# Fewer expert pairs made between the matmuls of a gate table: 18 early pairs instead of 22

**Profile.** One profiled execution on the slowest core, in us unless ns is written; L12 is line 12 of the kernel. 1 busy time (PEld: TensorE's weight loads), 2 busy tenths in 40 slices (PEclk: granted clock), 3 DMA queues, 4 the chain that ended last, 5 costly groups with the idle time before them and its releaser, 6 DMA issues. The chain is left out here.

```text
span 2935.6 us, 44543 instructions
## 1 busy us (share of the span) xinstructions
PE 2464.9 (84%) x18264; PEld 2383.5 (81%) x18264; DVE 1922.1 (65%) x2982; ACT 1077.7 (37%) x1468; POOL 193.6 (7%) x143
## 2 busy tenths in 40 slices
PE   2657999899999997757999899999996753696997
PEld 2546889899999996657889899999996752586997
DVE  5676977576666665466977575555554899454665
ACT  2223123444444443223123444444443311343453
POOL 0000047000000000000057000000000000000000
PEclk7778999999999998878999999999998876898998
DMA  6442533586666664312533585555554310242452
GB/s 250 137 160 99 176 110 110 185 296 230 228 229 227 223 234 145 101 58 95 179 108 109 193 284 183 182 183 182 183 181 148 108 51 0 72 162 68 158 187 87
DMA packets 132617, 462.24 MB, mean 157 GB/s; under 512 B 14848, under 2 KB 15104, under 8 KB 131840
## 3 DMA queue, kind: packets, MB, share of 16 engines
q1 hardware_dynamic: 131760, 457.84, 46.6%
q10 hardware_dynamic: 720, 2.54, 0.2%
HBM read 447.21 MB, written 13.11 MB: 157 GB/s over the span
## 5 line engine op out<-in xcount | busy, mean ns | idle before, releaser
L294 PE MATMUL banks<-normed_hi,ring_hi 128*128 128x256 f32 x2416 | 695.4, 288 | 136.4 <-DVE normed_lo L333 136.4
L1086 DVE TENSOR_TENSOR ring_lo<-ring,ring_hi 128x1024 fp32r<-128x1024 f32 x424 | 519.1, 1225 | 367.3 <-ACT ring_hi L1045 367.3
L295 PE MATMUL banks<-normed_lo,ring_hi 128*128 128x256 f32 x2416 | 691.3, 286 | 0.0
L296 PE MATMUL banks<-normed_hi,ring_lo 128*128 128x256 f32 x2416 | 691.1, 286 | 0.0
L1045 ACT ACTIVATE ring_hi<-ring 128x1024 fp32r<-128x1024 f32 x424 | 447.1, 1055 | 440.1 <-PE banks L308 274.5
L306 PE MATMUL banks<-work_lo,ring_hi 128*128 128x256 f32 x2048 | 581.3, 284 | 24.8 <-DVE work_lo L1106 24.8
L294 PEld LDWEIGHTS banks<-normed_hi,ring_hi 128*128 128x128 f32 x2416 | 472.3, 195 | 139.5 <-DVE normed_lo L333 139.2
L307 PE MATMUL banks<-work_lo,ring_hi 128*128 128x256 f32 x2048 | 580.9, 284 | 0.0
L308 PE MATMUL banks<-work_lo,ring_lo 128*128 128x256 f32 x2048 | 580.8, 284 | 0.0
L295 PEld LDWEIGHTS banks<-normed_lo,ring_hi 128*128 128x128 f32 x2416 | 472.1, 195 | 0.3
L296 PEld LDWEIGHTS banks<-normed_hi,ring_lo 128*128 128x128 f32 x2416 | 471.7, 195 | 0.0
(11 more groups left out here) (306 smaller groups left out, 2649.8 us busy)
## 6 DMA issues: line engine op xcount, KB each, us to landing
ring<-wstream SPq DMA_DIRECT2D x760, 512.0 KB, 3.3
arena<-wstream SPq DMA_DIRECT2D x56, 512.0 KB, 4.5
spill<-one_hots SPq DMA_DIRECT2D x44, 256.0 KB, 4.2
pool_and_keys<-spill SPq DMA_DIRECT2D x16, 256.0 KB, 3.9
rstd<-spill SPq DMA_DIRECT2D x14, 256.0 KB, 3.8
routes<-spill SPq DMA_DIRECT2D x14, 256.0 KB, 4.0
residual<-xT SPq DMA_DIRECT2D x1, 1024.0 KB, 5.5
arena<-mixconst SPq DMA_DIRECT2D x2, 512.0 KB, 4.6
```

Of the source, the lines that this page charges most:

```text
L294: pe.matmul(dst, w_hi[:, o], hi[:, k, :], start=(k == 0), stop=False)
L295: pe.matmul(dst, w_hi[:, o], lo[:, k, :], start=False, stop=False)
L296: mm = pe.matmul(dst, w_lo[:, o], hi[:, k, :], start=False, stop=(k == KD - 1))
L1086: dve.tensor_tensor(RING_LO[:, i % SLOTS, :], RING[:, i % SLOTS, :], RING_HI[:, i % HIGHS, :].bitcast(F32), ALU.subtract).then_inc(S("spli ...
```

**Old kernel.**

- time, median of 3: 2936.94 us (2936.46 to 2937.8)
- the profiled execution: 2937.38 us, span 2935.6 us
- mean granted TensorE clock: 0.914 of full speed
- TensorE busy: 2464.9 us (84%), 18264 instructions
- VectorE busy: 1922.1 us (65%)
- ScalarE busy: 1077.7 us (37%)
- GpSimd busy: 193.6 us (7%)
- data moved by DMA: 462.24 MB, mean 157 GB/s

**Computes.**

```python
s1 = jnp.einsum('thd,kd->thk', q[..., :half], sub_keys[0])
s2 = jnp.einsum('thd,kd->thk', q[..., half:], sub_keys[1])
v1, i1 = lax.top_k(s1, PEER_TOPK)
v2, i2 = lax.top_k(s2, PEER_TOPK)
cand = v1[..., :, None] + v2[..., None, :]
cidx = i1[..., :, None] * PEER_NKEYS + i2[..., None, :]
top, pos = lax.top_k(cand, PEER_TOPK)        # 16 of 256
eidx = take_along_axis(cidx, pos)
gate = jax.nn.softmax(top, axis=-1)
...
u = expert_u[eidx]
act = jax.nn.gelu(jnp.einsum('td,thkd->thk', h, u))
y = jnp.einsum('thk,thkd->td', gate * act, expert_v[eidx])
```

**Patch.** One constant: AHEAD, the number of pairs of each layer whose first product is made early, goes from 22 to 18. AHEAD_PICK stays 11, so between the gate matmuls 7 pairs are made instead of 11 (112 matmuls instead of 176, over 64 groups). All that is counted from AHEAD follows: four fewer spills and reloads, four more pairs made in full in the expert loop, and the order in which the weight units are streamed.

```diff
-AHEAD = 22
+AHEAD = 18
 AHEAD_PICK = 11
```

**Estimate beforehand.** TensorE was taken to bound the gate table before, VectorE and GpSimd in turn after, and TensorE the expert loop. Per layer 23 - 8 = 15 us, 30 for two: 2937 + 30 = 2967 us, 8 times in 10 between 2953 and 2984.

**After the run.** Slower: a run takes 0.98% more time than it did.

The kernel became slower: 2965.43 us (2964.95 to 2965.74, 4 runs), a ratio of 1.0098 to the kernel before (2936.7 us, the median of the 4 runs it is compared with), with a 95% interval of 1.0081 to 1.0116. The profiled span went from 2935.6 to 2963.2 us, 27.6 us more.

The account below looks back on a forecast made before the run.

Parts of the forecast that it names:

- TensorE sets the pace of the gate table before, by 2.08 us for a group: Gate table before the change: four gate matmuls and 2.75 early ones take TensorE 2.08 us per group, 133 us for 64.
- The two engines that make the one-hots exclude each other: Gate table: VectorE (1.21 to 2.06 us) and GpSimd (median 1.04, at most 2.06) each stretch by about the other's need.
- 1.95 us for a group, 8 us gained for a layer: Gate table after: VectorE and GpSimd allow 1.95 us per group, 125 us, gaining about 8 of TensorE's 27.5 us.
- Four pairs cost 23 us for a layer in the expert loop, since TensorE never rests: Expert loop: each pair made there needs 2 x 24 more matmuls at 0.12 us, 5.76 us; four cost 23 us.
- The strongest way to the other side, TensorE at 1.65 us and the kernel faster by 9 us: Gate table: VectorE and GpSimd overlap better, TensorE limits; 4.5 us saved per layer, 2928 us; chance of faster 0.08.

**Why the prediction was right.**

The forecast was 2967 us (2953 to 2984), the time 2965.43 us. The main cause of the slowdown is that the gate table could not get shorter by the work that TensorE lost, because VectorE and GpSimd take turns there at 1.98 us for a group of tokens, while the four pairs cost their full price in the expert loop. What shows it: at 18 early pairs, with GpSimd's multiplication left out, the kernel took 2924.01 us instead of 2965.43, and with VectorE's one-hots cut down instead, 2927.27 us (a single run).

- **TensorE sets the pace of the gate table before, by 2.08 us for a group.** Right. With GpSimd's multiplication left out at 22 pairs the time was 2934.16 us, a ratio of 0.999 (0.998 to 1.0): next to nothing to be had there. The gate matmuls of the first layer spanned 133.3 us, as forecast.
- **The two engines that make the one-hots exclude each other.** Right, and it decided the sign. Alone, VectorE's instruction took 1.226 us (median, GpSimd's multiplication left out) and GpSimd's 1.041 us (VectorE's work cut down); together their medians were 1.809 and 2.016. It isn't the round of waits through the three one-hot buffers: an undisturbed instruction of VectorE, one of GpSimd and the 1.20 us from the start of the gate matmuls to VectorE's next start (442.69 to 443.89) are 3.5 us, for three groups in flight, so such a round would allow a group every 1.2 us. The Trainium skill gives a reason, on the page SBUF — State Buffer, section "Who interferes with whom": a VectorE instruction with two SBUF inputs contends with a GpSimd instruction that reads SBUF, and one of them waits. The one-hots have two SBUF inputs (the routes and the iota), the multiplication reads SBUF, and the medians above agree with it. No run here moved an operand elsewhere, so that this is the reason is not shown by a run; that the two hinder each other is.
- **1.95 us for a group, 8 us gained for a layer.** Close. The 1.95 was guessed from one interval, 1.92 us, that began at the start of the first gate matmuls (387.06 us); GpSimd's first instruction had ended at 387.00, and the second ended at 388.98, so the interval was 1.98 us, just what a group took after the change. By 1.98 us, 64 groups give 64 x (2.08 - 1.98) = 6.4 us; the gate tables became 8.8 and 8.5 us shorter. The rest is not in a sum of steady groups. In the first layer the first three gate starts spanned 6.30 us before (387.06 to 393.36) and 5.12 after (384.82 to 389.94). TensorE began slowly in both: in the 8 us from the first gate matmul the granted clock averaged 0.71 before and 0.75 after; with less work for TensorE, that probably costs less, which no run separates. Three groups after these and the last one still came at TensorE's shorter distances (1.74 to 1.86 us), worth 0.8 us, and 0.5 us fell away between the last gate matmul and the expert loop.
- **Four pairs cost 23 us for a layer in the expert loop, since TensorE never rests.** Right. From its first matmul to the last of its second product the loop took 23.6 us more in the first layer and 23.8 in the second, against 4 x 5.76 = 23.0, so spills, reloads and splits did stay off the path but for 0.8 us at most. Going on from 18 to 14 pairs cost 44.7 us for both layers, 5.6 us for a pair.
- **The strongest way to the other side, TensorE at 1.65 us and the kernel faster by 9 us.** It didn't come about, but it is what the change would do without the turns: with the multiplication left out, 18 pairs (2924.01 us) beat 22 (2934.16 us) by 10.2 us.

In the trace of the kernel before, the hint was that both engines had instructions of two lengths, mostly about 1.04 and 2.0 us for GpSimd and 1.22 and 2.0 for VectorE, for the same shape. Their busy times and VectorE's 0.65 us of idle time before an instruction (62.9 us in 96 waits) looked like room; most of it was the other engine's turn: in the first layer, GpSimd was at work in 29.0 of the 29.5 us that VectorE sat idle before its instructions (from the fourth on).

**What to carry to other kernels.**

When work is taken from the engine that sets the pace, ask for the pace of the next one with its waits inside: an instruction that takes very different times for one shape may be waiting for something while it counts as busy. Two engines that take turns count as one resource, with nearly the sum of their times (here 1.98 us of 2.27). A job that fills the gaps of such a stretch is free up to that resource's pace: here 11 pairs brought TensorE to 2.08 us for a group, just above the 1.98 us of the two others, so a pair moved out gained about 2 us in a layer and cost nearly 6 elsewhere.

**What the runs showed of the hardware that was not expected.**

- The turns overlap a little: alone the two instructions take 1.226 + 1.041 = 2.27 us, in turns a group takes 1.98, so 0.29 us of each round runs side by side. In the kernel before, the one that began first kept its length and the other was stretched: VectorE from 444.38 us took 1.22 and GpSimd from 444.46 took 2.05; then GpSimd from 446.47 took 1.03 and VectorE from 446.57 took 2.01.
- TensorE's short rests did not lower its clock: at 14 pairs it was busy for 59.95 of 80 us in the gate table, with rests of 0.39 and 0.82 us, and the granted clock of that window was 1.00, the upper level (2.4 GHz). After the 12.4 us rest between gate table and expert loop the granted clock was 0.50 (524.4 to 527 us), the lower level (1.2 GHz): matmuls started 0.21 us apart at first, then 0.12.
